# Opening of a hybrid decoder layer: second conv slot ahead of the third modulation slot, and another order of rows, columns and products

## The diff under test

In the stream, conv slot 1 and ada slot 2 change places. ScalarE splits conv slot 1 one turn earlier, ahead of the copy of rows 2, and VectorE makes its low part one turn earlier. The first half of conv slot 2 is rounded on ScalarE after the copy of rows 7 and no longer ahead of the activation tile 6, and the second half after tile 7. On TensorE the products of tiles 0 and 1 with both conv slots stand ahead of rows 2, and the products behind them come later relative to the rows.

```diff
--- before.py
+++ after.py
@@ -37,7 +37,7 @@
 SHARED_K = 3
 
 FIRST = 2
-STREAM = [("ada", 0), ("conv", 0), ("ada", 1), ("ada", 2), ("conv", 1),
+STREAM = [("ada", 0), ("conv", 0), ("ada", 1), ("conv", 1), ("ada", 2),
           ("ada", 3), ("ada", 4), ("ada", 5), ("ada", 6), ("ada", 7), ("conv", 2)]
 _ada = KT
 for _s in [("conv", j) for j in range(FIRST, CT)] + [("qk", j) for j in range(CT)] + [("v", 0), ("v", 1)]:
@@ -526,13 +526,14 @@
             copy_rows(0)
             split_hi_first(0)
             for k in range(KT):
-                if k == 3:
+                if k == 2:
                     split_hi_first(1)
                 if k >= 1:
                     copy_rows(k)
-                if k >= KT - 2:
-                    first_pair_hi(k - KT + 2)
+                if k == KT - 1:
+                    first_pair_hi(0)
                 xn_high(k)
+            first_pair_hi(1)
 
             def conv_gate(j):
 
@@ -847,7 +848,7 @@
                     xn_low(k)
                 if k == 0:
                     split_lo_first(0)
-                elif k == 2:
+                elif k == 1:
                     split_lo_first(1)
                 elif k == KT - 1:
                     dve.wait_ge(hi_done, FIRST + 1)
@@ -1262,22 +1263,28 @@
             ada_rows(1)
             first_products(0, (0,))
             ada_columns(1)
+            first_products(1, (0,))
+            first_products(0, (1,))
+            first_products(1, (1,))
             ada_rows(2)
             ada_columns(2)
-            first_products(1, (0,))
+            ada_rows(3)
             first_products(2, (0,))
-            ada_rows(3)
-            first_products(0, (1,))
             ada_columns(3)
-            first_products(1, (1,))
             ada_rows(4)
             first_products(2, (1,))
             ada_columns(4)
-            for k in range(5, KT):
-                ada_rows(k)
-                first_products(k - 2, (0,))
-                ada_columns(k)
-                first_products(k - 2, (1,))
+            ada_rows(5)
+            first_products(3, (0,))
+            ada_columns(5)
+            first_products(3, (1,))
+            ada_rows(6)
+            first_products(4, (0,))
+            ada_columns(6)
+            ada_rows(7)
+            first_products(4, (1,))
+            ada_columns(7)
+            first_products(5)
             first_products(KT - 2)
             first_products(KT - 1)
 
```

## What the kernel has to compute

```python
sc = silu(c)                                   # (1, 1024)
mod = sc @ ada_w + ada_b                       # 6 * 1024 columns: sh1, sc1, g1, sh2, sc2, g2
xn = rmsnorm(x, norm1_g) * (1.0 + sc1) + sh1   # (256, 1024)
proj = xn @ w_in                               # q, k, v, ca, cg
a = ca * sigmoid(cg)                           # 512 conv channels, then a causal conv of 31 taps
...                                            # attention, group norm, output projection, gated MLP
```

## The kernel as it stood

| what | value |
|---|---|
| time, median of 3 runs | 345.4 us (345.01 to 345.84) |
| the profiled execution's own time | 344.74 us |
| its span | 342.9 us |
| TensorE busy (PE) over the span | 330.9 us, 97% |
| VectorE (DVE), ScalarE (ACT), GpSimd (POOL) busy | 250.6, 180.2, 79.1 us |
| TensorE busy from 10 to 20 us, 20 to 25 us, 25 to 36 us | 8.60, 3.81, 11.00 us |
| TensorE busy from 36 to 42 us | 4.50 us |
| TensorE busy from 42 to 91 us | 49.00 us |
| bytes moved from 10 to 48 us | 412 to 425 GB/s |
| granted TensorE clock, all slices | 1.0 of full speed |

### One profiled run, no edit

How to read it: one execution, slowest core, us unless ns; L and a number is a source line. 1 busy time by engine, 2 the same in 40 slices (tenths; PEclk the granted TensorE clock), 3 DMA queues, 4 the chain that set the end, 5 groups by cost and what they waited for, 6 DMA issues and landing times.

```text
span 342.9 us, 6242 instructions
## 1 busy us (share of the span) xinstructions
PE 330.9 (97%) x2433; PEld 290.8 (85%) x2433; DVE 250.6 (73%) x483; ACT 180.2 (53%) x269; POOL 79.1 (23%) x121
## 2 busy tenths in 40 slices
PE   7979899999999999999999999999999999999995
PEld 6657788878665689999989898989898969898983
DVE  1564599999867457588887696969696765858556
ACT  4643654435456694668746636363636364555520
POOL 7392079749870600300000000000000001000000
PEclk9999999999999999999999999999999999999999
DMA  7999989999997944206546657484757466300003
GB/s 270 428 421 417 416 317 295 322 375 347 349 393 286 425 148 135 115 1 247 201 168 241 195 205 283 181 316 182 309 186 310 174 204 205 143 2 1 2 0 122
DMA packets 15293, 80.04 MB, mean 233 GB/s; under 512 B 1686, under 2 KB 3102, under 8 KB 8096
## 3 DMA queue, kind: packets, MB, share of 16 engines
q1 hardware_dynamic: 14864, 78.97, 61.3%
q0 software_dynamic: 256, 0.54, 0.8%
q10 hardware_dynamic: 144, 0.13, 0.1%
HBM read 78.57 MB, written 1.06 MB: 232 GB/s over the span
## 4 chain that ended last, share of the span: by engine, by line
PE 86%; DMA 4%; DVE 4%; ACT 3%; issue 2%; ACTq 0%; DVEq 0%
PE bank L1158 23%; PE bank L1159 22%; PE bank L1160 22%; PE bank L1181 3%; DMA raw<-in_stream 3%; PE bank L1482 2%; PE bank L1483 2%; PE bank L1484 2%; PE bank L1209 2%; DVE w_lo L770 1%; DMA xt<-in_x_t 1%; PE bank L1425 1%; PE bank L1444 1%; PE bank L1433 1%; PE bank L1598 1%
## 5 line engine op out<-in xcount | busy, mean ns | idle before, releaser
L1158 PE MATMUL bank<-act_hi,w_hi 128*128 128x256 f32 x464 | 133.1, 287 | 1.8 <-ACT act_hi L509 1.1
L1159 PE MATMUL bank<-act_lo,w_hi 128*128 128x256 f32 x464 | 131.2, 283 | 0.0
L1160 PE MATMUL bank<-act_hi,w_lo 128*128 128x256 f32 x464 | 131.1, 283 | 0.0
L1158 PEld LDWEIGHTS bank<-act_hi,w_hi 128*128 128x128 f32 x464 | 88.8, 191 | 8.7 <-issue 6.8
L750 DVE TENSOR_TENSOR w_lo<-raw,w_hi 128x2048 fp32r<-128x2048 f32 x33 | 75.6, 2292 | 23.2 <-ACT w_hi L468 23.2
L1159 PEld LDWEIGHTS bank<-act_lo,w_hi 128*128 128x128 f32 x464 | 88.9, 192 | 0.4
L1160 PEld LDWEIGHTS bank<-act_hi,w_lo 128*128 128x128 f32 x464 | 88.8, 191 | 0.0
L468 ACT ACTIVATE w_hi<-raw 128x2048 fp32r<-128x2048 f32 x41 | 78.3, 1910 | 19.9 <-DMA raw<-in_stream 13.9
L402 POOL TENSOR_TENSOR w_lo<-raw,w_hi 128x512 fp32r<-128x512 f32 (+1 forms) x48 | 51.5, 1107 | 31.7 <-ACT w_hi L468 21.4
L876 DVE SCALAR_TENSOR_TENSOR bank<-glu,cols,bank 128x227 f32<-128x227 f32 (+28 forms) x116 | 44.1, 482 | 0.0
L710 ACT ACTIVATE bias<-bank,cols 128x256 f32<-128x256 f32 x44 | 22.3, 558 | 30.3 <-PE bank L1160 30.3
(11 more groups left out here) (205 smaller groups left out, 435.4 us busy)
## 6 DMA issues: line engine op xcount, KB each, us to landing
raw<-in_stream SPq DMA_DIRECT2D x55, 1024.0 KB, 6.9
raw<-in_stream SPq DMA_DIRECT2D x32, 512.0 KB, 6.7
xt<-in_x_t SPq DMA_DIRECT2D x2, 512.0 KB, 4.6
bias<-toeplitz_rows SPq DMA_DIRECT2D x1, 1024.0 KB, 10.7
xt<-in_x_t SPq DMA_DIRECT2D x1, 1024.0 KB, 6.9
out<-xmod SPq DMA_DIRECT2D x3, 256.0 KB, 2.0
gate<-gate_rows POOLq DMA_DIRECT2D x2, 256.0 KB, 6.3
gates_b<-in_ada_b_gates SPq DMA_DIRECT2D x1, 256.0 KB, 8.4
```

The costliest lines, as they stand in the source:

```text
L1158: nc.tensor.matmul(o, sh, mh, start=first, stop=False)
L1159: nc.tensor.matmul(o, sh, ml, start=False, stop=False)
L1160: return nc.tensor.matmul(o, sl, mh, start=False, stop=last)
```

## Expected

TensorE was taken as the bound, through when the opening's last product is issued. Idle time rising from 3.5 to 4.2 us, with spacings returning 0.7, left the opening ending at 42.0: no change, 345.3 us, between 344.2 and 346.4.

## Timing with the edit

The kernel now needs 0.68% more time.

| | before | after the change |
|---|---|---|
| median of 16 runs | 344.48 us (343.92 to 347.19) | 347.8 us (346.0 to 355.04) |
| ratio of after to before | | 1.0068, 95% interval 1.0042 to 1.0093 |
| the profiled execution's own time | 344.74 us | 351.38 us |
| its span | 342.9 us | 349.6 us |
| its mean granted TensorE clock | 1.0 | 0.976 |

The change makes the kernel slower by about 2.3 us (344.48 x 0.0068). The span of 349.6 us is therefore not the typical size of the loss. The shorter executions lost clock too: the mean clock of the 16 lies between 0.971 and 0.995, none at 1.0.

The account below looks back on a forecast made before the run.

Parts of the forecast that it names:

- The wait of 1.50 us ahead of the last columns: TensorE's wait in the opening for the copy of the last rows, claimed to fall away: 1.50 us.
- Idle stretches of 2.6, 0.5 and 1.1 us: TensorE waits forecast from about 17.5 us, ahead of the columns at 24.0 and the third tile's first product at 26.7.
- This sum: TensorE's opening: idle time rises from 3.5 to 4.2 us, closer spacings return 0.7, so it ends as before.
- The opening ends at 42.0, as before: TensorE's last opening product, now issued at about 42.1 us, was to come at 42.0, so no change.
- the way to the other side: TensorE's idle stretch drops its clock, or the third tile slips behind GpSimd's fills: 1.5 us more, 346.9; slower 0.27.
- Gain 1.5 us: TensorE's opening: the copy of the last rows is issued ahead of conv slot work on ScalarE, saving 1.5 us.

## Looking back

### Why the prediction was wrong

The prediction was 345.3 us, between 344.2 and 346.4, and no change; the kernel takes 347.8 us against 344.48 (medians of 16), ratio 1.0068 (1.0042 to 1.0093).

The main cause is TensorE's granted clock. The change leaves TensorE idle for 2.60 us from about 17.4 us on, the clock falls to 1.2 GHz there, and the products that follow start 0.21 to 0.22 us apart instead of 0.12. All 16 executions of the changed kernel have a mean clock of 0.995 or less. With transposes, work that nothing needs, put into the three waits of its opening (2.6, 0.5 and 1.1 us), and nothing else altered, all ten executions have 0.997 to 1.0 and the ratio to the kernel before is 0.9988 (0.9956 to 1.002): the loss is gone.

The second half of the cause is that the change took away the slack that used to hide a low clock. The kernel before waited 1.50 us near 37 us for work behind conv slot 2's landing. With the 16 transposes taken out that it has of its own between the columns of tile 0 and the rows of tile 1, so that TensorE idled 1.20 us more and its clock fell, it lost 3.4 us of full clock in the opening. It was 2.42 us late ahead of that wait and 0.65 us late behind it: the wait was gone. The changed kernel has no such wait. At a mean clock of 0.993 to 0.995 its spans have a median of 344.6 us, those of before 342.95. The slack covers only so much: at 0.983 to 0.985 those of before have 345.95.

Point by point:

- The wait of 1.50 us ahead of the last columns was to fall away: it did.
- Idle stretches of 2.6, 0.5 and 1.1 us were to come about: they measured 2.60, 0.51 and 1.11. The starts forecast behind them (rows 22.4, columns 24.0, third tile 26.7 us) came out where transposes in the first wait kept the clock: 22.36, 23.93 and 26.66.
- At full clock the opening was to end as before: with the waits filled the first modulation row of the stage behind it starts at 47.92 us, before at 48.09. This sum was right.
- The step that failed: "The opening ends at 42.0, as before" priced the idle 2.6 us by its length alone and took the matmuls behind it at their full-clock spacing. The drop stood in the text only as the way to the other side, at 346.9 us, with 0.27 for slower. A lower clock came in all 16 executions. The 1.5 us it was priced at fit the nine at a mean clock of 0.993 to 0.995 (344.6 against 343.2 us with all waits filled); the other seven, at 0.971 to 0.984, have spans of 347.4 to 353.2 us.
- The second step that failed: "Gain 1.5 us" booked the removed wait as pure gain, set against the new idle time. It was also the reserve for slow matmuls, and the new idle time is what made them slow.

The Trainium skill, page "TensorE: Matmul & The Clock Gate", section "Part 1: The HAM clock gate (the "warmup" mystery)", says that the array's clock is set by how busy TensorE has lately been, at half rate or full rate. The traces agree: away from the moments at which it changes the granted clock is 0.50 or 1.00 here, and it dropped in or behind the idle stretches of 2.60, 2.21, 2.10 and 1.20 us.

What stays open: the kernel before also runs below full clock in most of the executions recorded beside the experiments, and no trace of such an execution of it, unaltered, was taken, so where its clock falls is not shown. The share of the 2.3 us that belongs to the lost slack and the share that belongs to longer low stretches are not separated either. The spans at full clock still spread from 342.6 to 344.5 us. The changed kernel itself was not run again beside the experiments, where the kernel before took 345.22 and 345.64 us instead of 344.48. With the rows of modulation slot 2 alone put back ahead of the second tile's products, TensorE still idled 2.10 us and lost clock (0.987 to 0.995), yet the kernel took 344.95 us, no longer than before; how fast that order is at full clock is not known.

The profiles also show a clock of 1.00 for the first 10 us, and the rows there do not bear that out: the norm's 16 matmuls that start at 5.85 us take 5.58 us in the kernel before and, from 5.86 us on, 3.72 us in the changed one. A mean of 1.0 therefore does not vouch for the start of an execution, and why the start differs is not shown.

### What to carry to other kernels

When a reorder moves work out of a wait of the engine that bounds the kernel, price the new idle stretch twice: by its length, and by the clock of what comes behind it. A wait of that engine for work behind a late transfer can be the reserve that makes earlier slow work free; whoever removes it should ask what then sets the end. And one profile at full clock does not tell how a kernel runs in general: look at the granted clock of every execution.

### What the runs showed of the hardware that was not expected

- Gaps of 2.60 us (the change), 2.10 and 2.21 us (two variants whose rows waited for their landing) and 1.20 us (the kernel before without its fill) were each followed by a stretch at 1.2 GHz. Shorter and like ones were also passed at full clock: 0.90, 1.09 and 1.50 us in the profiled execution of before, 1.45 us with ten transposes in the gap. One and the same gap went both ways: the 1.12 us ahead of the third tile were passed at full clock with twenty transposes in the 2.60 us wait, and followed by half clock with ten.
- Ten transposes in the 2.6 us gap did as well as twenty: medians of ten executions 345.75 and 346.54 us, and five of ten at 0.999 or 1.0 with either.
- The same kernel differs from execution to execution: the changed one has mean clocks of 0.971 to 0.995 and spans of 344.2 to 353.2 us.
- Moving one 1 MB slot ahead of another in the stream was visible to the consumer: the rows of modulation slot 2 started at 17.54 us before, without a wait, and at 19.65 us with the slots exchanged and those rows again ahead of the second tile's products, after 2.10 us of waiting for the landing.
